# MLP products on scaled but unnormed x, a modulation chunk ahead of the output, attention reordered

### What is the reference?

```python
for l in range(DEPTH):
    h = rms_norm(x, g_mix[l])
    q_a, k_a, v_a, u_b, cq_c, ckv_c, kpe_c, gate_logits = jnp.split(h @ w_in[l], ...)
    ...
    branches = jnp.einsum('bsnc,ncd->bsnd', jnp.stack([y_a, y_b, y_c], axis=2), w_branch[l])
    gates = jax.nn.sigmoid(gate_logits.reshape(b, s, N_BRANCHES, D_MODEL))
    x = x + jnp.einsum('bsnd,bsnd->bsd', gates, branches) @ w_out[l]
    h = rms_norm(x, g_mlp[l])      # x * rsqrt(mean(x*x) + EPS) * g
    x = x + jnp.square(jax.nn.relu(h @ w_up[l])) @ w_down[l]
```

### What does the change do?

The MLP takes x times its gain, without the division by the root mean square, as its input. Since relu(a h) squared is a squared times relu(h) squared for positive a, the squared activations are multiplied by 1 / (mean(x*x) + EPS) for each token. ScalarE writes the high parts straight from x, VectorE the low parts; the square root of ScalarE in this place goes, and VectorE takes the sum of squares from its bank after the low parts. The squares go to another buffer. One of the last two modulation chunks is streamed between the two output chunks and multiplied ahead of the output product; seven filler products ahead of the MLP go. In the attention, the gate tanh comes ahead of the split of the next weight unit on ScalarE, and the split goes behind the copies of the turned shares and of the attended rows; the last head's sums are inverted and its shares formed one step sooner; in layer 1 the convolution taps stand behind the splits of odd steps only, and the split of the latent branch's rows comes after the loop.

```diff
@@ -89,7 +89,7 @@
...
     order += [("mod", MOD_WINDOW), ("branch", 0), ("branch", 1)] + [("mod", c) for c in MOD_CONV]
-    order += [("branch", 2), ("mod", MOD_OUT), ("out", 0), ("out", 1)] + [("mod", c) for c in MOD_MLP]
+    order += [("branch", 2), ("mod", MOD_OUT), ("out", 0), ("mod", MOD_MLP[0]), ("out", 1), ("mod", MOD_MLP[1])]
     return order + [("mlp", c) for c in range(MLP_CHUNKS)]
@@ -391,6 +391,7 @@
...
         PL["rows"] = wide[:, 2048:4096].rearrange("p (a b) -> p a b", a=4)
+        SQUARES = wide[:, 2048:4096].rearrange("p (a b) -> p a b", a=KT)
         gates = wide[:, 0:24 * T].rearrange("p (a b) -> p a b", a=24)
@@ -670,7 +671,7 @@
...
                     load_chunk(n)
-                    if n == chunk_of(LAYERS - 1, "mod", MOD_MLP[0]):
+                    if n == chunk_of(LAYERS - 1, "mod", MOD_MLP[1]):
                         S.wait(sp, "mixed", LAYERS - 1)
@@ -747,7 +748,8 @@
...
             def rms_sum(tag):
-                over_features(lambda j, k: scratch[:, k, :], [KT], "sum", *tag, squares_of=tag)
+                src = SQUARES if tag[0] == "mlp" else scratch
+                over_features(lambda j, k: src[:, k, :], [KT], "sum", *tag, squares_of=tag)
@@ -961,15 +963,15 @@
...
-            def banks_free():
-                for b in range(4):
+            def banks_free(bs):
+                for b in bs:
                     if fills["free"][b] is not None:
...
                 n0 = chunk_mlp(l)
-                banks_free()
+                banks_free(range(3))
                 fb, rb, db = S.base("filled"), S.of("mlp_hidden_base", l)[1], S.base("mlp_chunk_done") + 1
@@ -1020,6 +1022,7 @@
...
                 up(0, 0, by_pairs=True)
+                banks_free((3,))
                 S.give(zero_sums("mod_copied", l), "mlp_chunk_done")
@@ -1115,11 +1118,11 @@
...
                 mod_site(l, MOD_OUT)
+                mod_site(l, MOD_MLP[0])
                 to_model(l)
-                mod_site(l, MOD_MLP[0])
+                mod_site(l, MOD_MLP[1])
+                fills["n"] = 3
                 rms_sum(("mlp", l))
-                mod_site(l, MOD_MLP[1])
-                keep_clock(7)
                 if l == 0:
@@ -1659,7 +1662,6 @@
...
             def tanh_gates(l, pair):
-                split_after(l, pair)
                 g = pair - 10
@@ -1668,7 +1670,8 @@
...
-                S.give(act.activation(flat2(scratch[:, 2 * pair:2 * pair + 2, :]), flat2(x[:, 2 * pair:2 * pair + 2, :]), ACT.Square),
+                dst = SQUARES if tag[0] == "mlp" else scratch
+                S.give(act.activation(flat2(dst[:, 2 * pair:2 * pair + 2, :]), flat2(x[:, 2 * pair:2 * pair + 2, :]), ACT.Square),
                        "x_squares", *tag, pair)
@@ -1753,8 +1756,9 @@
...
                 latent_root(l)
-                tanh_gates(l, 10)
-                tanh_gates(l, 11)
+                for pair in (10, 11):
+                    tanh_gates(l, pair)
+                    split_after(l, pair)
                 for i in range(2):
@@ -1768,17 +1772,23 @@
...
                             softmax_exps(l, u)
-                        if 1 <= u <= 2 * HEADS:
+                        if 1 <= u < 2 * HEADS:
                             shares(l, u - 1)
-                    for u in (2 * pair, 2 * pair + 1):
-                        if u in GATE_UNITS:
-                            tanh_gates(l, GATE_UNITS[u])
+                    gate_pairs = [GATE_UNITS[u] for u in (2 * pair, 2 * pair + 1) if u in GATE_UNITS]
+                    for g in gate_pairs:
+                        tanh_gates(l, g)
+                        if g != gate_pairs[-1]:
+                            split_after(l, g)
                     if 1 <= pair <= HEADS:
...
                         attended(l, pair - 2)
-                    if pair == 6:
+                    if pair == HEADS - 1:
+                        shares(l, 2 * HEADS - 1)
+                    if gate_pairs:
+                        split_after(l, gate_pairs[-1])
+                    if pair == (8 if l else 6):
                         S.wait(act, "y_kept", l, 3)
@@ -1849,8 +1859,11 @@
...
                     square_x(pair, "mlp", l)
-                root(("mlp", l), D, eps_rms, ("sum", "mlp", l))
-                high_rows("mlp", l)
+                S.wait(act, "filled", "out", l, 3)
+                for k in range(KT):
+                    ins = act.activation(split["h"][:, k, :], x[:, k, :], ACT.Copy, scale=prm("g_mlp", l * KT + k))
+                    if k % 2:
+                        S.give(ins, "h_high", "mlp", l, k // 2)
                 copy_mod(l)
@@ -2464,19 +2477,23 @@
...
                         scores(l, u)
-                    if u >= 1:
+                    if 1 <= u < 2 * HEADS:
                         invert_sums(l, u - 1)
+                    if u == 2 * HEADS - 1:
+                        invert_sums(l, u)
                     if l == 0 and u < HEADS:
                         bias_steps(2)
-                    conv_taps(l, (1 if u < HEADS else 9 if u < 14 else 5) if l == 0 else 4)
-                    if l and u % 2 and u < 2 * HEADS:
+                    if l == 0:
+                        conv_taps(l, 1 if u < HEADS else 9 if u < 14 else 5)
+                    elif u % 2:
                         for v in (u - 1, u):
...
                                 split_after(l, GATE_UNITS[v])
-                    if l and u == 14:
-                        y_low(l, 2)
+                        conv_taps(l, 8 if u < 6 else 6)
+                first, second, third = BRANCH_ORDER[l]
+                if l:
+                    y_low(l, 2)
                 conv_taps(l, TAPS * CT)
-                first, second, third = BRANCH_ORDER[l]
                 mix_in(l, first, (0, 1))
@@ -2533,7 +2550,19 @@
...
                 dve.wait_ge(S.sem("x_added"), n)
-                norm_split("mlp", l, "g_mlp", split["scratch"])
+                for k in range(KT):
+                    if k % 2 == 0:
+                        S.wait(dve, "h_high", "mlp", l, k // 2)
+                    ins = dve.scalar_tensor_tensor(out=split["scratch"][:, k, :], in0=x[:, k, :], scalar=prm("g_mlp", l * KT + k),
+                                                   in1=split["h"][:, k, :].bitcast(F32), op0=ALU.mult, op1=ALU.subtract)
+                    if k % 2:
+                        S.give(ins, "h_ready", "mlp", l, k // 2)
+                bank = take(dve, "sum", "mlp", l)
+                m = S.give(dve.tensor_scalar(stat[:, 1, 0:T], bank[:, 0:T], 1.0 / D, EPS, ALU.mult, ALU.add), "dve_read")
+                read("dve_read", m, "sum", "mlp", l)
+                dve.wait_ge(S.sem("dve_read"), m)
+                link(dve.reciprocal(stat[:, 1, 0:T], stat[:, 1, 0:T]))
+                over_mean = stat[:, 1, 0:T].unsqueeze(1).to_broadcast([P, 2, T])
@@ -2543,9 +2572,12 @@
...
                         dve.tensor_tensor(v, v, v, ALU.mult).then_inc(S.sem("mlp_square"), 1)
-                        dve.wait_ge(S.sem("mlp_square"), i * 8 + (square_base + 2 * j + 1))
+                        dve.wait_ge(S.sem("mlp_square"), i * 12 + (square_base + 3 * j + 1))
+                        by_token = v.rearrange("p (a b) -> p a b", a=2)
+                        dve.tensor_tensor(by_token, by_token, over_mean, ALU.mult).then_inc(S.sem("mlp_square"), 1)
+                        dve.wait_ge(S.sem("mlp_square"), i * 12 + (square_base + 3 * j + 2))
                         dve.tensor_copy(hi, v).then_inc(S.sem("mlp_square"), 1)
-                        dve.wait_ge(S.sem("mlp_square"), i * 8 + (square_base + 2 * j + 2))
+                        dve.wait_ge(S.sem("mlp_square"), i * 12 + (square_base + 3 * j + 3))
                         dve.tensor_tensor(split["smax"][:, 4 + j % 2, :], v, hi.bitcast(F32), ALU.subtract).then_inc(S.sem("mlp_hidden"), 1)
@@ -2563,7 +2595,7 @@
...
                 S.base("mlp_low", lb + 2 * MLP_CHUNKS)
-                S.base("mlp_square", square_base + 2 * MLP_CHUNKS)
+                S.base("mlp_square", square_base + 3 * MLP_CHUNKS)
                 S.base("mlp_hidden", hb + MLP_CHUNKS)
...
                     unit_split(1, UNITS[1][0])
```

### Where does the old version spend its time?

One profiled execution on the slowest core, in us unless ns is written; L12 is line 12 of the kernel. 1 busy time (PEld: TensorE's weight loads), 2 busy tenths in 40 slices (PEclk: granted clock), 3 DMA queues, 4 the chain that ended last, 5 costly groups with the idle time before them and its releaser, 6 DMA issues.

```text
span 2163.2 us, 32282 instructions
## 1 busy us (share of the span) xinstructions
PE 2045.9 (95%) x13444; PEld 1438.7 (67%) x13444; DVE 1048.0 (48%) x1975; ACT 636.2 (29%) x1097; POOL 9.3 (0%) x16
## 2 busy tenths in 40 slices
PE   8999999999997999999997999999988999999987
PEld 7876779998986889999986644443334644443333
DVE  6899965555967665565447522222213522222212
ACT  2124344333356343344336211111112211111111
POOL 0000000000000000000000000000000000000000
PEclk9999999999999999999998999999999999999999
DMA  7445574446535655434233999999999899999995
GB/s 279 156 156 234 214 292 156 169 181 246 222 117 210 247 225 195 178 134 167 79 132 141 371 420 426 426 425 428 427 425 427 359 420 426 426 425 427 426 426 250
DMA packets 50084, 621.29 MB, mean 287 GB/s; under 512 B 5552, under 2 KB 5680, under 8 KB 12080
## 3 DMA queue, kind: packets, MB, share of 16 engines
q1 hardware_dynamic: 49824, 619.51, 70.6%
q10 hardware_dynamic: 144, 0.13, 0.0%
HBM read 618.57 MB, written 1.05 MB: 286 GB/s over the span
## 4 chain that ended last, share of the span: by engine, by line
PE 65%; DMA 18%; DVE 11%; ACT 4%; issue 2%; SPq 0%; DVEq 0%; ACTq 0%
PE bank L1460 13%; DMA ring<-in_experts 10%; PE bank L727 8%; PE bank L1483 7%; DMA arena<-in_experts 6%; PE bank L769 4%; PE bank L770 4%; PE bank L771 4%; PE sums L983 3%; PE sums L982 3%; PE sums L981 3%; PE bank L981 3%; PE bank L982 3%; PE bank L983 3%; PE sums L1493 2%; DMA ring<-in_stream 2%
## 5 line engine op out<-in xcount | busy, mean ns | idle before, releaser
L2520 DVE TENSOR_TENSOR ring_split<-ring,arena_split 128x2048 fp32r<-128x2048 f32 x64 | 144.1, 2289 | 153.0 <-ACT arena_split L1824 152.9
L2979 DVE TENSOR_TENSOR wide<-bank,wide 128x256 f32<-128x256 f32 x64 | 27.2, 425 | 383.7 <-ACT wide L2012 383.7
L2986 DVE SCALAR_TENSOR_TENSOR scratch_split<-bank,small,wide_split 128x512 fp32r<-128x512 f32 x64 | 48.0, 751 | 272.3 <-ACT wide_split L2020 272.3
L1824 ACT ACTIVATE arena_split<-ring 128x2048 fp32r<-128x2048 f32 x64 | 119.3, 1907 | 154.5 <-PE sums L983 144.1
L2012 ACT ACTIVATE wide<-bank 128x256 f32<-128x256 f32 x64 | 24.7, 385 | 438.0 <-PE bank L1460 438.0
L1460 PE MATMUL bank<-ring,h 128*64 128x512 f32 x640 | 143.5, 594 | 9.8 <-DMA ring<-in_experts 9.8
L981 PE MATMUL bank<-h_split,arena_split 128*128 128x256 f32 x512 | 145.7, 285 | 1.6 <-DVE scratch_split L2337 1.6
L981 PE MATMUL sums<-smax_split,arena_split 128*128 128x256 f32 x512 | 144.9, 283 | 0.0
L982 PE MATMUL sums<-smax_split,arena_split 128*128 128x256 f32 x512 | 144.9, 283 | 0.0
L983 PE MATMUL sums<-smax_split,ring_split 128*128 128x256 f32 x512 | 144.9, 283 | 0.0
L982 PE MATMUL bank<-scratch_split,arena_split 128*128 128x256 f32 x512 | 144.9, 283 | 0.0
(11 more groups left out here) (426 smaller groups left out, 4513.3 us busy)
## 6 DMA issues: line engine op xcount, KB each, us to landing
ring<-in_stream SPq DMA_DIRECT2D x99, 2048.0 KB, 8.1
ring<-in_experts SPq DMA_DIRECT2D x96, 2048.0 KB, 28.9
arena<-in_experts SPq DMA_DIRECT2D x72, 2048.0 KB, 26.5
arena<-in_experts SPq DMA_DIRECT2D x22, 1024.0 KB, 23.9
stat<-in_experts SPq DMA_DIRECT2D x22, 512.0 KB, 24.6
scratch<-in_experts SPq DMA_DIRECT2D x22, 512.0 KB, 26.2
extra<-in_experts SPq DMA_DIRECT2D x2, 2048.0 KB, 20.7
arena<-in_stream SPq DMA_DIRECT2D x1, 2048.0 KB, 29.2
```

Source lines behind the costliest of these rows:

```text
L1824: act.activation(HI[("up", "down")[part]][:, j % 2, :], ring[:, slot, 2048 * part:2048 * part + 2048], ACT.Copy).then_inc(S.sem("mlp_high" ...
L2520: dve.tensor_tensor(split["ring"][:, slot, 2048 * part:2048 * part + 2048], v, HI[("up", "down")[part]][:, j % 2, :].bitcast(F32), ALU.sub ...
```

### How long did it take before?

| | before |
| --- | --- |
| time, median of 3 | 2167.72 us (2167.17 to 2168.48) |
| profiled execution, its time | 2164.98 us |
| profiled execution, span of the trace | 2163.2 us |
| TensorE busy | 2045.9 us (95%) |
| VectorE busy | 1048.0 us (48%) |
| ScalarE busy | 636.2 us (29%) |
| granted TensorE clock, mean | 0.989 of full |

### What was expected?

The prediction took TensorE to bound the kernel in its two MLPs, with gains from the gaps ahead of them and layer 1's attention. It summed 8 + 4 + 1 = 13 us to reach 2154 us, range 2145 to 2164.

### Faster or slower?

Run time stayed within half a per cent, up by 0.16%.

The changed kernel takes 2171.1 us (median of 20 runs, 2166.72 to 2173.33), the kernel before 2168.01 us (median of 20 runs on the same chips). The ratio is 1.0016 with a 95% interval of 1.0009 to 1.0023: 3 us slower, where 13 us faster was forecast. The profiled execution took 2170.71 us, with a span of 2168.9 us. A ratio and its interval come from the fast runs of both kernels and can differ slightly from the quotient of the two medians.

A forecast was written before the change was run, and what follows sets the result against it.

The forecast's parts named there:

- MLP entry: Ahead of each MLP: splitting x without waiting for the sum cuts 8.75 us to 4.1; 4 us gained per layer, 8 in all.
- The extra product of VectorE: In each MLP chunk: the added product, under 0.8 us, falls under an up product.
- The modulation chunk ahead of the output fills a wait: The modulation chunk moved ahead fills a wait of TensorE for the mixed rows; no size given.
- dropping the seven fillers: The clock fillers ahead of the MLP: dropping them is free.
- The loop of layer 1's attention: ScalarE and VectorE, 12.07 us per pair of heads: becomes 11 to 13 us, no net gain in the steady part.
- The end of the attention: Layer 1: the last shares no longer stand behind a split on both engines; 3 to 4 us gained.
- 1 us in layer 0: Layer 0's attention: 1 us gained.
- The 1 us for the first gates: Layer 1's attention, first gates: 1 us gained.
- The other side: Layer 1's attention: late split lengthens the loop to 15 us in six pairs, 18 us lost against 13 gained, 2172.5 us; slower 0.04.

### Why was the prediction wrong?

The forecast was 2154 us, 13 us of gain, with 0.87 for faster; the kernel became 3 us slower. Main cause: the reordering of layer 1's attention lengthened the loop of ScalarE and VectorE from 12.07 to 14.42 us a pair of heads, and the reordering cost 11 us of the whole kernel (with the reordered attention alone it took 2179.72 us against 2168.3). The new MLP entry gained what was forecast for it (with the attention put back whole, 2160.79 us against 2168.3, ratio 0.9954). Two parts of the reordering are told apart below: the late split, in which ScalarE splits the next weight unit behind its copies and no longer ahead of the gate tanh, and the grouped taps, in which VectorE does the taps of the convolution behind its half of that split and no longer between two heads.

**MLP entry, 4 us a layer: right.** The forecast let the scaled x be split without the sum of squares. From the end of the second output unit to the end of the layer the trace gained 4.1 us in layer 0 and 4.7 us in layer 1. From the last sum into x to the last low half 4.8 us pass (793.88 to 798.71) where 9.4 passed before (784.41 to 793.81). In the chain after, the first pair costs 0.90 us for the high parts and 0.89 us for the low ones, with no root and no reciprocal ahead of it:

```profile
793.27 0.61 DVE x L2547
793.91 0.07 ACT wide L1674
794.13 0.31 issue
794.44 0.90 ACT h_split L1864 x2
795.39 0.06 issue
795.45 0.89 DVE scratch_split L2556 x2
796.34 0.14 issue
796.48 0.35 PE bank L983
```

The extra product of VectorE cost nothing that shows, as forecast: it takes 692 ns in each chunk, and in layer 0's MLP VectorE still stood idle for 62.2 us ahead of the splits of the weights, waiting for ScalarE:

```profile
L2577 DVE TENSOR_TENSOR smax<-smax,stat 128x512 f32<-128x512 f32 x14 | 9.7, 692 | 0.5
```

The Trainium skill, page "VectorE: DVE Perf Modes", section "The TRN2 errata — SBUF-src ops pay a fixed extra latency per instruction", has (N+151)/0.96 ns for an fp32 operation on two tensors. For N = 512 elements in a row that gives 691 ns and for N = 2048, the weight split, 2291 ns; this case's traces agree with 692 and 2288 to 2291 ns.

**The modulation chunk ahead of the output fills a wait: not shown as a gain.** From the split ahead of the last branch to the end of the second output unit, layer 1 took 53.8 us before, 54.2 with the reordered attention alone, and 54.4 to 54.9 us in the kernels that moved the chunk, 0.6 to 1.1 us more than before. Layer 0 from the load of the output weights to the same point took 32.2 us before and 32.0 after. It hid in layer 0, and what it cost in layer 1 is at most about 1 us, near the spread between traces. That dropping the seven fillers is free was not tried alone; the first 7 us of each MLP in the changed kernel show a granted clock of 1.00.

**The loop of layer 1's attention stays at 11 to 13 us: this is the step that failed.** It measured 14.42 us. The forecast named both moves, the split behind three copies and six taps behind VectorE's half, but set them off against the taps that left the space between two scores. By the runs they do not cancel. The late split puts 0.48 + 0.75 + 0.27 = 1.50 us in the loop; six taps and their wait (0.86 + 0.24 + 1.27 = 2.37 us) take the place of four (1.65 us), 0.7 us more. That is 2.2 of the 2.35 us measured. The parts were measured one by one: 12.91 us with the taps grouped and the split early, 13.6 us with the split late and the taps as before, 12.1 us with neither. The copies, the split and the four taps (1.65 us, 0.41 each) stood in the trace of before, so the sum could have been made there. Of the eight taps of a turn in the kernel before, only the four between the two heads stood in the chain; the others ran while ScalarE did the exponentials. Behind the split all six stand in it.

**The end of the attention, 3 to 4 us: right in size; 1 us in layer 0: not there.** From the exponentials of the fifteenth head of layer 1 to the first weight split of the second branch it took 24.4 us before, 20.3 in the changed kernel and 21.4 with the split and the taps put back but the early last shares and the moved split of the latent rows kept. With the whole attention put back it is 24.4 again. So the end gained 3.0 us without the two moves and 4.1 with them. TensorE's last wait for shares, 4.7 us before, fell to 3.4 with both put back and to 1.3 in the changed kernel, which has one of 4.4 us a step earlier. The gain is there, and the longer loop hides it in the total. Layer 0's attention gained nothing: its load of the output weights starts at 263.15 us before and 263.12 after, and in the two traces where the clock was granted 0.96 and 0.97 near 150 to 200 us, at 265.90 with the old order of layer 0 and 265.75 with the new one. The 1 us for the first gates was not tried alone; in the first turns it could not be told from the 1.5 us by which equal code differs.

**The other side, named and given 4 chances in 100.** The forecast's rival was this mechanism: the split stands behind what TensorE must finish, and the loop grows to 15 us. Measured were 14.42, 2.35 more than before, and 12.07 + 1.50 + 0.7 make 14.3 us for the new order. The rival's time of 2172.5 us is 1.4 us from the measured one, and this is in part luck: it set 18 us lost against 13 gained, and the runs show 11 lost by the attention, its better end counted in, and 7 to 10 gained. Layer 1's attention took 124.9 us after and 114.3 before: 7.8 us more from the first to the ninth head, 6.9 more in the next three turns, 4.1 less at the end.

The stretch from 200 to 230 us behind the end of layer 0 had a granted clock of 0.83, the mean of stretches at 1.2 and at 2.4 GHz, against 0.96 in the like stretch with split and taps put back (view of windows: length, TensorE busy us, clock, DMA share, GB/s):

```profile
699.70:729.70 30.00, 22.97 (x160) 0.83 0.54 211
```

```profile
699.00:729.00 30.00, 30.00 (x234) 0.96 0.52 196
```

The two hold different work, though: with both put back the loop is over at 697 us, and in the changed kernel it runs to 709. The kernel before had 0.84 in the last turns of its own loop, from 674 to 704 us. So the waits of the loop go with a low clock in either order, and these rows do not show what the clock cost.

**What the two parts cost together.** Over layer 1's attention the grouped taps alone cost 2.6 us (115.5 against 112.9 with neither), the late split alone 2.8 us (115.6) and both 12.0 us (124.9). In three steady turns the costs add up: 2.4 us for the taps, 4.4 for the late split, 6.9 for both. From the first to the ninth head the taps cost 1.8 us, the late split nothing (54.6 against 55.2), and both 6.3 us. At the end each of the three orders is 1.0 to 1.6 us shorter than with neither. So 5 of the 6.6 us by which the pair exceeds the sum of its parts arise in the first turns, where TensorE is busiest. The clock may have a share in this: with the late split alone it was granted in full there (1.00), against 0.94 with neither and 0.92 with both. That TensorE's own work hides one part and not both is argued, not shown; no run changed the early turns alone.

### What carries over to other kernels?

When two engines hand work to each other in each turn, write down the turn of the new order in series, item by item, from the old trace's durations, before judging an order by what it frees. An item is free in one place and costs in full in another: four taps a turn ran beside the other engine's exponentials and cost nothing, and behind the split all six stood in the turn. And a change with a good part and a bad part can come out as nothing: here -7 to -10 and +11 us gave +3. Last, a change that is forecast in parts is judged in parts: mark the same work in each trace, not an instruction that the change itself moved.

### What did the runs show that was not expected?

Two reorderings that each cost under 3 us alone cost 12 us of attention together, though the steady turn grew by the plain sum of the two. And the same instructions took 2 us more or less in stretches that no edit touched: from 25 to 60 us behind the end of layer 0 the granted clock was 0.95 in the changed kernel and with the attention put back whole, and 1.00 in the five others, and from the end of layer 0 to the first exponentials the two took 99.1 and 99.2 us, the others 96.9 to 97.6. The first turns of one and the same attention code took 53.7 us at a mean clock of 0.97 and 55.2 at 0.94. A gain or loss read from one pair of traces carries such an error.
